# Transposing x of six of eight tiles on VectorE instead of TensorE, and an earlier start of the first layer norm

**Profile.** The page is one execution under the profiler, slowest core; times in us unless marked ns, Lnnn a source line. Parts: engine busy times, 40 slices in busy tenths (PEclk is TensorE's granted clock), DMA queues, the critical chain, the costliest instruction groups (busy, mean ns, idle before and its releaser), DMA issues.

```text
span 2080.1 us, 33991 instructions; the slowest of 8 cores (2072.7 to 2080.1 us)
## 1 busy us (share of the span) xinstructions
PE 2014.6 (97%) x11168; PEld 1002.7 (48%) x11168; DVE 1273.8 (61%) x1798; ACT 984.0 (47%) x1856; POOL 143.9 (7%) x231
## 2 busy tenths in 40 slices
PE   4999999999999999998999999999899999999998
PEld 3554555455454555544444455555444444444443
DVE  4445545555544565567888878878664675566563
ACT  4332333333211111138998888888853454345331
POOL 1100000000051132000000000000000000000000
PEclk9999999999999999999999999999999999999999
DMA  9873333333296987750215121123844434533333
GB/s 227 197 198 121 98 128 118 105 115 126 81 179 172 242 212 197 184 178 15 83 52 147 37 86 53 60 72 94 183 175 159 182 143 162 183 145 153 148 129 135
DMA packets 63496, 284.54 MB, mean 137 GB/s; under 512 B 6240, under 2 KB 27744, under 8 KB 39136
## 3 DMA queue, kind: packets, MB, share of 16 engines
q1 hardware_dynamic: 57568, 244.62, 33.7%
q0 software_dynamic: 5760, 37.75, 10.8%
HBM read 230.18 MB, written 89.92 MB: 154 GB/s over the span
## 4 chain that ended last, share of the span: by engine, by line
PE 93%; DVE 3%; DMA 2%; issue 1%; ACT 1%; DVEq 0%; SPq 0%; POOLq 0%; ACTq 0%; POOL 0%
PE bank L849 54%; PE bank L950 21%; PE bank L937 5%; PE bank L858 3%; PE bank L896 2%; PE bank L904 2%; PE bank L886 2%; DMA ws<-wsl 1%; PE bank L841 1%; PE bank L877 1%; PE bank L876 1%; DVE mx L1316 1%; PE bank L924 1%; PE bank L925 1%; DMA hx_d<-S 1%
## 5 line engine op out<-in xcount | busy, mean ns | idle before, releaser
L849 PE MATMUL bank<-hT,ws 128*128 128x512 bf16 x5376 | 1202.9, 380 | 14.2 <-DVE ag L1295 7.8
L849 PEld LDWEIGHTS bank<-hT,ws 128*128 128x128 bf16 x5376 | 521.6, 98 | 623.4 <-issue 25.4
L1047 ACT ACTIVATE th<-bank 128x512 f32<-128x512 f32 x200 | 116.2, 581 | 589.2 <-PE bank L849 577.3
L950 PE MATMUL bank<-ws,mixC 128*128 128x512 bf16 x1024 | 241.9, 379 | 0.5 <-DVE mixC L1398 0.5
L950 PE MATMUL bank<-ws,mixM 128*128 128x512 bf16 x1024 | 241.9, 379 | 0.0
L1114 ACT ACTIVATE junk<-r 128x512 bf16<-128x512 f32 x128 | 79.9, 624 | 284.5 <-DVE r L1409 257.2
L1235 DVE SCALAR_TENSOR_TENSOR hst<-th,bank 128x512 bf16<-128x512 f32 x64 | 44.0, 688 | 255.4 <-ACT th L1047 255.4
L1409 DVE TENSOR_TENSOR r<-r,bank 128x512 f32<-128x512 f32 x128 | 86.9, 683 | 128.8 <-PE bank L950 127.9
L950 PEld LDWEIGHTS bank<-ws,mixC 128*128 128x128 bf16 x1024 | 100.1, 98 | 121.5 <-issue 1.0
L950 PEld LDWEIGHTS bank<-ws,mixM 128*128 128x128 bf16 x1024 | 100.2, 98 | 120.8
L1058 ACT ACTIVATE P<-sc,nm 128x385 bf16<-128x385 f32 x256 | 154.7, 609 | 4.1 <-DVE nm L1318 2.5
(11 more groups left out here) (107 smaller groups left out, 1858.2 us busy)
## 6 DMA issues: line engine op xcount, KB each, us to landing
xin<-xs SPq DMA_DIRECT2D x32, 1024.0 KB, 6.6
ws<-wsl POOLq DMA_DIRECT2D x32, 1024.0 KB, 13.7
hT<-ht_d SPq DMA_DIRECT2D x16, 2048.0 KB, 15.3
r<-xs SPq DMA_DIRECT2D x32, 1024.0 KB, 4.9
y<-r SPq DMA_DIRECT2D x32, 1024.0 KB, 3.8
ht_d<-hT SPq DMA_DIRECT2D x8, 2048.0 KB, 7.6
hx_d<-S SPq DMA_DIRECT2D x64, 136.0 KB, 3.1
hx<-hx_d SPq DMA_DIRECT2D x8, 1088.0 KB, 8.9
```

The lines of the kernel that those rows point to most:

```text
L849: ins = e.matmul(pb[:, 0:n], lhsT=w3[:, k, col:col + 128], rhs=src[:, k, t0:t0 + n], start=(k == 0), stop=(k == 15))
L950: ins = e.matmul(pb[:, :], lhsT=(mixC, mixM)[kh][j % 2][:, k, blk * 128:blk * 128 + 128], rhs=w8[:, k, :], start=(kh == 0 and k == 0), sto ...
L1047: e.activation(out=t[:, 0:n], in_=banks[bank_of[key]][:, c0:c0 + n], func=AF.Tanh, scale=0.5).then_inc(done, 1)
```

**Old kernel.**

- median of three runs: 2083.11 us (2080.73 to 2084.41)
- the profiled execution: 2082.02 us, span 2080.1 us on its slowest core
- spans of the cores: 2072.7 to 2080.1 us
- TensorE (PE) busy: 2014.6 us, 97%
- VectorE (DVE) busy: 1273.8 us, 61%
- ScalarE (ACT) busy: 984.0 us, 47%
- GpSimd (POOL) busy: 143.9 us, 7%
- chain of work that ended last: PE 93%, DVE 3%, DMA 2%, issue 1%, ACT 1%
- moved by DMA: 284.54 MB

**Reference program.**

```python
D_MODEL, SEQ, DEC_SEQ = 2048, 4096, 8192   # 4 prompts of 4096, 2 samples of 8192, one layer
C_CONV, CONV_WIDTH, HEAD_DIM, N_KV_HEADS, GROUP = 1024, 31, 128, 2, 4

def conformer_conv(u_val, u_glu, w_dw, b_dw, ln_g, ln_b, w_pw):
    h = u_val * jax.nn.sigmoid(u_glu)
    h = depthwise_conv(h, w_dw, width=31, same padding) + b_dw
    h = jax.nn.silu(layer_norm(h, ln_g, ln_b))
    return h @ w_pw

def mixer_layer(x, norm_g, w_in, w_dw, b_dw, ln_g, ln_b, w_pw, sink, w_out):
    h = rms_norm(x, norm_g)
    c_val, c_glu, c_gate, q, k, v, a_gate = jnp.split(h @ w_in, split_points, axis=-1)
    q, k = apply_rope(q), apply_rope(k)
    conv_out = conformer_conv(c_val, c_glu, ...) * jax.nn.silu(c_gate)
    attn_out = banded_sink_attention(q, k, v, sink) * jax.nn.silu(a_gate)
    return x + jnp.concatenate([conv_out, attn_out], axis=-1) @ w_out

y = rms_norm(mixer_layer(x, ...), final_norm_g)
```

**Modification.** For fronts 10 to 33 (x of tiles 2 to 7) TensorE's transposes and VectorE's products out of PSUM go. ScalarE scales x two steps ahead, with groups of 32 channels put in another order, the block goes to DRAM (xn_d) and comes back with groups of 32 rows spread over the partitions (xt), VectorE's 32x32 transposes write it to hT, and sixteen products in place apply the gain. The fronts of a tile stand at steps 1, 2, 3 and 5 instead of 2, 4, 6 and 8. In the second wave's last chunk all convolution groups come before the last four gate projections; chunks 0 to 6 of the first layer norm's input are loaded from DRAM before that wave's end, and chunk 7 is copied straight from hcs. The statistics start at step 3 instead of 6 and the chunks at step 6 instead of 9. Semaphores and their waits follow.

```diff
-    if j < NT - 1 and s in (2, 4, 6, 8):
-        return [6 + 4 * j + s // 2 - 1]
+    if j < NT - 1 and s in (1, 2, 3, 5):
+        return [6 + 4 * j + (1, 2, 3, 5).index(s)]
...
+def scaled_fronts(j, s):
+
+
+    i = W0_ORDER.index((j, s)) + 2
+    far = fronts(*W0_ORDER[i]) if i < len(W0_ORDER) else []
+    return [n for n in next_fronts(j, s) if n < 10] + [n for n in far if n >= 10]
...
-def fronts_before(j):
-
-    return 4 if j == 0 else 6 + 4 * j
+def ht_ready(j):
+
+    return (8, 20)[j] if j < 2 else 20 + 16 * (j - 1)
...
-STAT_STEP = 6
+STAT_STEP = 3
...
-LN0_FIRST = 9
+LN0_FIRST = 6
...
+def wave1_order(j):
+
+    if j < NT - 1:
+        return [(kind, i) for i in range(8) for kind in ("cg", "cv")]
+    o = []
+    for i in range(4):
+        o.extend([("cg", i), ("cv", 2 * i), ("cv", 2 * i + 1)])
+    return o + [("cg", i) for i in range(4, 8)]
...
+            def store_xn(n):
+                e.wait_ge(xn_done, n + 1)
+                if n >= 14:
+                    e.wait_ge(xt_in[n % 2], 64 * ((n - 14) // 2 + 1))
+                e.dma_start(out=xn_d[n % 4, :, :], in_=xn[n % 2][:, :]).then_inc(xn_out[n % 2], 16)
+
+            def load_xt(n):
+                e.wait_ge(xn_out[n % 2], 16 * ((n - 10) // 2 + 1))
+                if n < 12:
+                    e.wait_ge(pe_unit, unit_value[("vgh", 7)])
+                else:
+                    e.wait_ge(xtr_done, n - 11)
+                for a in range(4):
+                    e.dma_start(out=xt[n % 2][32 * a:32 * a + 32, :].rearrange("i (t c) -> i t c", t=4),
+                                in_=xn_d[n % 4, :, 512 * a:512 * a + 512].rearrange("(t i) c -> i t c", i=32)).then_inc(xt_in[n % 2], 16)
...
             for j, s in W0_ORDER:
                 for n in next_fronts(j, s):
-                    load_x(n + 2)
+                    if n >= 10:
+                        load_xt(n)
+                if (j >= 1 and s == 8 or (j, s) == (0, 9)) and j + 1 < NT:
+                    store_ht(j + 1)
...
-                if fronts(j, s) and (fronts(j, s)[-1] - 5) % 4 == 0 and fronts(j, s)[-1] > 5:
-                    store_ht(front_home(fronts(j, s)[-1])[0])
+                for n in scaled_fronts(j, s):
+                    if n >= 10:
+                        store_xn(n)
+                    load_x(n + 2)
...
+                if j > 0:
+                    store_hc(j - 1)
                 e.wait_ge(cgate_done, 8 * j + 4)
                 e.dma_start(out=cg_d[j, :, 0:4, :], in_=cgs[:, 0:4, :]).then_inc(cg_out[0], 16)
-                if j > 0:
-                    store_hc(j - 1)
+                if j == NT - 1:
+                    e.wait_ge(hc_out, 16 * 7)
+                    e.wait_ge(pe_unit, unit_value[("cg", NT - 1, 5)])
+                    e.dma_start(out=hcp[:, 0:7, :], in_=hc_d[0, :, 0:7, :]).then_inc(hcp_in, 16)
+                    e.wait_ge(trb_done, 4 * j + 1)
+                    e.dma_start(out=hcp[:, 7, :], in_=hcs[:, 0:512]).then_inc(hcp7_in, 16)
+                    store_hc(j)
                 e.wait_ge(cgate_done, 8 * j + 8)
                 e.dma_start(out=cg_d[j, :, 4:8, :], in_=cgs[:, 4:8, :]).then_inc(cg_out[1], 16)
                 load_hx(j + 2)
-            store_hc(NT - 1)
...
-            e.wait_ge(pe_unit, unit_value[("cg", NT - 1, 7)])
-            e.dma_start(out=hcp[:, :, :], in_=hc_d[0, :, :, :]).then_inc(hcp_in, 16)
...
-                    transpose_x(n)
+                    if n < 10:
+                        transpose_x(n)
...
-                for oc in range(8):
-                    project(("cg", j, oc), weights(10 + oc // 2), 128 * (oc % 2), hT[j % 2], 0, 512)
-                    if oc == 0:
-                        e.wait_ge(hx_in[j % 2], 16 * (j // 2 + 1))
-                        e.wait_ge(tb_done, 4 * j + 4)
-                    conv_group(j, oc)
+                for kind, i in wave1_order(j):
+                    if kind == "cg":
+                        project(("cg", j, i), weights(10 + i // 2), 128 * (i % 2), hT[j % 2], 0, 512)
+                    else:
+                        if i == 0:
+                            e.wait_ge(hx_in[j % 2], 16 * (j // 2 + 1))
+                            e.wait_ge(tb_done, 4 * j + 4)
+                        conv_group(j, i)
...
-                if n >= 2:
+                if 2 <= n < 12:
                     e.wait_ge(pe_unit, unit_value[("ht", n - 2, 1)])
+                elif n >= 12:
+                    e.wait_ge(xn_out[n % 2], 16 * ((n - 12) // 2 + 1))
...
-                e.activation(out=xn[n % 2][:, :], in_=xb[:, :], func=AF.Copy, scale=ssq[:, n % 8:n % 8 + 1]).then_inc(xn_done, 1)
+                o, i = xn[n % 2][:, :], xb[:, :]
+                if n >= 10:
+                    o, i = o.rearrange("p (a b c) -> p b a c", a=4, c=32), i.rearrange("p (b a c) -> p b a c", a=4, c=32)
+                e.activation(out=o, in_=i, func=AF.Copy, scale=ssq[:, n % 8:n % 8 + 1]).then_inc(xn_done, 1)
...
+            def front_transpose(n):
+                j, b = front_home(n)
+                if b == 0:
+                    e.wait_ge(pe_unit, unit_value[("glu", j - 2, 7)])
+                    e.wait_ge(ht_out[j % 2], 16 * (j // 2))
+                e.wait_ge(xt_in[n % 2], 64 * ((n - 10) // 2 + 1))
+                e.transpose(out=hT[j % 2][:, :, b * 128:(b + 1) * 128].rearrange("p k (t i) -> p t k i", i=32),
+                            in_=xt[n % 2][:, :].rearrange("p (t k c) -> p t k c", t=4, c=32)).then_inc(xtr_done, 1)
+
+            def gain(j, half):
+
+                e.wait_ge(xtr_done, 4 * (j - 1))
+                for k in range(8 * half, 8 * half + 8):
+                    e.tensor_scalar(out=hT[j % 2][:, k, :], in0=hT[j % 2][:, k, :], scalar1=cv[:, G_N + k:G_N + k + 1], scalar2=None, op0=ALU.mult).then_inc(ht_done, 1)
...
-                    norm_gain(n)
+                    if n < 10:
+                        norm_gain(n)
+                    else:
+                        front_transpose(n)
+                if j >= 1 and s in (6, 7) and j + 1 < NT:
+                    gain(j + 1, s - 6)
```

More of the change, by code:

```diff
@@ L139, in tensor_order @@
         for n in fronts(j, s):
-            front(n)
+            if n < 10:
+                front(n)
         if (j, s) == (0, 1):
@@ L143, in tensor_order @@
     for j in range(NT):
-        for oc in range(8):
-            o.extend([("cg", j, oc), ("cv", j, oc)])
+        o.extend([(kind, j, i) for kind, i in wave1_order(j)])
     for t in range(64 + AHEAD):
@@ L268, in build_nc @@
     v_d = nc.dram_tensor("v_d", [128, 34, 256], BF16).ap()
+    xn_d = nc.dram_tensor("xn_d", [4, 128, D], BF16).ap()
     hx_d = nc.dram_tensor("hx_d", [8, 128, NT, 544], BF16).ap()
@@ L311, in build_nc @@
         hTe = at("hTe", Z + 32768, [128, 16, 256], BF16)
+        xt = [at(f"xt{i}", Z + 32768 + 4096 * i, [128, D], BF16) for i in range(2)]
         khst = at("khst", Z + 40960, [128, 2, 256], BF16)
@@ L365, in build_nc @@
         xin_in = [sem(f"xin_in{i}") for i in range(4)]
+        xn_out = [sem(f"xn_out{i}") for i in range(2)]
+        xt_in = [sem(f"xt_in{i}") for i in range(2)]
         w_in_sem = [sem(f"w_in{i}") for i in range(RING)]
@@ L381, in build_nc @@
         hc_in = [sem(f"hc_in{i}") for i in range(2)]
-        hcp_in, hcp_out = sem("hcp_in"), sem("hcp_out")
+        hcp_in, hcp7_in, hcp_out = sem("hcp_in"), sem("hcp7_in"), sem("hcp_out")
         mixc_in = [sem(f"mixc_in{i}") for i in range(2)]
@@ L388, in build_nc @@
         pe_unit, stat_done = sem("pe_unit"), sem("stat_done")
-        dsq_done = sem("dsq_done")
+        dsq_done, xtr_done = sem("dsq_done"), sem("xtr_done")
         const_done, ms_done, ht_done, glu_done, tr_done = sem("const_done"), sem("ms_done"), sem("ht_done"), sem("glu_done"), sem("tr_done")
@@ L488, in store_ht @@
             def store_ht(j):
-                e.wait_ge(ht_done, 2 * fronts_before(j))
+                e.wait_ge(ht_done, ht_ready(j))
                 e.dma_start(out=ht_d[j, :, :], in_=hT[j % 2][:, :, :].rearrange("p k t -> p (k t)")).then_inc(ht_out[j % 2], 16)
@@ L781, in _ @@
             for j, s in W0_ORDER:
-                for n in next_fronts(j, s):
+                for n in scaled_fronts(j, s):
                     rms_pow(n)
@@ L792, in _ @@
                     if s == 1:
-                        e.wait_ge(pe_unit, unit_value[("ht", 33, 1)])
+                        e.wait_ge(ht_done, ht_ready(NT - 1))
                         load_tc(0)
@@ L815, in _ @@
             e.wait_ge(hcp_out, 16)
+            e.wait_ge(hcp7_in, 16)
             for L in range(22, NSLOT):
@@ L1079, in squares @@
                         e.wait_ge(hcp_in, 16)
+                    elif c == 7 and j == 0:
+                        e.wait_ge(hcp7_in, 16)
                     elif c == 0:
@@ L1456, in _ @@
             for j in range(NT):
[L1457 to L1460, removed]
+                for kind, i in wave1_order(j):
+                    if kind == "cg":
+                        conv_gate(j, i)
+                    else:
```

(3 more changed lines are left out.)

**After the run.** The kernel now needs 0.57% less time.

The changed kernel takes 2069.43 us (median of 4 runs, 2068.44 to 2070.57) against 2082.86 us of the kernel before timed with it: ratio 0.9943, 95% interval 0.9931 to 0.9955. That is 13.4 us less, about half of what was forecast, and outside the range.

A forecast was written before the change was run, and what follows sets the result against it. The prediction took TensorE as the limit where the change acts, with VectorE keeping up. From 2083.1 us it took 21.4 us for transposes and 5 us for the earlier layer norm: 2056.7 us, predicted as 2056.5, range 2050 to 2065 us.

The forecast's parts named there:

- main term: In the six tiles changed: 24 of 34 blocks of transposes leave TensorE, taking 21.4 us off the path.
- the sum: Whole kernel: 2083.1 us less 21.4 for the transposes and 5 for the earlier layer norm, 2056.7 us.
- TensorE's transposes: Fronts 10 to 33: 24 x 16 transposes at a pace of about 56 ns leave TensorE, 21.4 us less.
- VectorE keeps up: Per changed tile: VectorE gets about 10 us net more on about 39 us of work in some 73 us; it fits.
- The other way that the prediction named: Six tiles: transposes at 9.6 us a block make TensorE wait for hT, kernel about 2095 us; slower had 0.05.
- Whatever leaves TensorE's queue shortens the kernel one for one: 220 to 500 us: TensorE, busy all 280.00 us, is the limit; work removed shortens the kernel equally if VectorE keeps up.
- The earlier layer norm gives 5 us: 860 to 1000 us: squares and statistics three steps earlier win back half of TensorE's 11.1 us idle, 5 us.

**Why the prediction was right in its main term and wrong in the sum.**

**The main cause of the outcome.** Taking the transposes of six tiles off TensorE gave 21.4 us, and reordering SyncE's queue in the first tile took 10.3 us back: TensorE reached the value projection of tile 1 at 146.7 instead of 136.4 us in the mean of the cores. With the 1.8 us of the layer norm's stretch that is 12.9 us net, for 13.4 us by the times. The reordering came with the change but has nothing to do with its idea. The loads of x moved from the head to the end of each step, and with that the first 2 MB store of hT went out 11 us earlier, beside the last loads of weights. With only this store (and a small table ahead of it) held back again the kernel took 2060.07 instead of 2069.43 us, and TensorE reached that projection at 138.2 us. With all x loads of the first tile at the head of their steps it took 2059.2 us. And the old kernel with only these loads moved back took 2089.42 instead of 2079.81 us. Times of different groups compare to some 3 us only, as the unchanged kernel took 2079.81 to 2082.86 us in them.

**TensorE's transposes: right.** The prediction read 21.1 us for 320 of them, a pace of 56 ns, and 21.4 us for the 384 that leave. From tile 1's first value matmul to tile 7's last the mean of the cores went from 443.2 to 421.8 us: 21.4 us. The Trainium skill, "TensorE: Matmul & The Clock Gate", section "Wait — 56ns, not 53.3ns?", states 55.6 ns from start to start for 128 columns at full clock. The trace agrees: 21.4 us / 384 is 55.7 ns.

**VectorE keeps up: right, at a lower price.** A block of 128x2048 was put at 3.8 us from another transpose's pace; it took 2.37 us. A product with the norm's gain was put at 0.3 us; one lasts 359 ns, but they overlap, and 80 of them kept VectorE busy for 22.9 us, 0.29 us each. A tile thus has 4 x 2.37 + 16 x 0.29 = 14.1 us of new work for the 10.4 us that left, about 4 us net instead of 10. VectorE went from 150.32 to 170.95 us busy in 280, with TensorE busy for all of it. The other way that the prediction named, transposes at 9.6 us a block and a kernel of 2095 us, did not come true.

**"Whatever leaves TensorE's queue shortens the kernel one for one": the step that failed.** It holds in the tiles where the transposes went, and not for the kernel. The prediction took the sum over the tiles that were changed and gave no term to the first tile, whose fronts stay on TensorE. The order of SyncE's queue there was in the diff, and it was not followed. Two things went wrong in it. First, the loads of x for fronts 6 and 7 went out behind the store of k: on one core at 48.93 instead of 44.77 us. ScalarE, in order, sat 12.3 instead of 8.1 us on the wait for one of them (13.0 instead of 9.3 us in the mean of the cores), with the copies of v behind it, and TensorE waited 3.1 instead of 0.4 us for those in the mean. GpSimd takes the power of the same square ahead of its next load of weights, so that load went out on the same core at 63.79 instead of 57.66 us. Second, and more: the load of x for front 11 waits until front 9 is scaled. At the head of its step it held the hT store back until the last weights were under way; at the end it does not. The last two loads of weights landed in 14.7 and 18.9 us in the mean of the cores, instead of 12.5 and 10.6 (11.6 and 11.1 with the store alone held back again), TensorE waited 3.3 to 11.5 us for weights on each core, where before it was 0 to 3.3, and its granted clock fell to 0.66 from 120 to 130 us on one core. Read in tens of microseconds from 110 to 140 us it fell below 1.00 on seven of the eight cores, before on none. On the core with 0.66, 32 matmuls behind the wait took 9.81 instead of 7.07 us. With only the two first loads of x early the start was 3.6 us shorter, with only the store late 8.5 us.

That two queues share the transfer engines is what the Trainium skill states in "DMA: Bandwidth & Descriptors", section "Queues, rings and completion order": each engine takes turns between the queue rows that have work, packet by packet. The trace agrees in its effect: GpSimd's weight loads, on a queue of their own, land in 18.9 instead of 10.6 us (the last one) beside SyncE's store, at a DMA share of 1.00 on one core.

**The earlier layer norm gives 5 us: the term that was mis-sized.** The traces show 1.8 us between the first convolution matmul and the first pointwise one (842.6 to 840.8 us), less than the distance of one core from another, and the kernel with this part undone took 2069.4 us, no different from 2069.43. The prediction took half of 11.1 us of idle time and named waits of 2.7, 4.9 and 2.5 us in it, but it had read the 4.9 us over 800 to 1050 us; in its own stretch, 860 to 1000 us, they are 2.5 us. The prediction counted the waits that would go and not those that would come. TensorE now waits for the squares at step 3, 5.9 us in the mean where it was 2.7. ScalarE reaches them late: VectorE waits 14.7 us for the store of chunk 6 before it can turn chunk 7 back, and the gate products that ScalarE's buffers wait for stand behind it. On the slowest core:

```profile
ACT th L1104 <- DVE cgs L1336: 18.1, 1, 18.1
...
DVE hcs L1352 <- DMA hc_d<-hcs: 15.9, 1, 15.9
...
PE bank L973 <- ACT sqa L1143: 7.2, 3, 5.1
```

These are the waits of all engines of the changed kernel from 860 to 960 us. The store is late because of traffic: it took 25.6 us to land behind hT, the rope tables and the windows, in a stretch of 30 us with a DMA share of 0.89 to 1.01 (850 to 880 us, same core). Issued ahead of them it was in time, the squares' wait fell to 2.6 us, and TensorE waited 2.3 to 6.2 us for hT instead, for a time of 2070.69 us. So the stretch before attention is short of DMA time, and what the early order gains it loses to whichever transfer comes last. Whether less traffic there would set free the 5 us wasn't tried.

**What to carry to other kernels.**

When a diff moves a DMA in a queue that runs in order, read what stood behind it: a wait at the head of a step can be the only thing that keeps a bulky store off the loads that the critical engine needs next. Sum a change over the stages it was made for, and then go once through every loop it touches in the other stages. And when a wait is removed in a stretch whose DMA share is near 1, ask which transfer lands last afterwards, as the wait may only change its name.

**What the runs showed of the hardware that was not expected.**

The pace of VectorE's 32x32 transposes of bf16 differs fourfold, and it goes with the order in which the data lie. Per element of a partition they took 2370 / 2048 = 1.16 ns with runs of 32 contiguous elements on both sides (hT), 1919 / 1024 = 1.87 ns with a strided input and a contiguous output (hcs), and 4.6 to 4.7 ns (2381 / 512) where each written element lies 34 bytes from the next (S). The Trainium skill, "Vector Engine (DVE) Microarchitecture Reference", section "The reshape front-end and per-opcode configuration", states that the transpose is pipelined for one element per cycle per lane; with three paces in these traces, at most the contiguous one can be that. The lengths differ too (2048, 1024 and 512 elements), but that explains little: S transposes of 544 elements took 2512 ns, 131 ns for 32 elements more, 4.1 ns each. No run changed the layout alone.

Here a wait cost TensorE more than its length: behind the wait of 3.28 us for weights the same 32 matmuls took 2.7 us longer, at a granted clock of 0.66 over those 10 us.
